# Mixer A's heads in pairs, and the value sums of six samples moved to VectorE and GpSimd

## The edit

- Mixer A's items go by pairs of heads: items i and i + 1 are the two heads of a pair on the same query tile. Both heads' scores are issued together, in pieces of 128 columns, the two heads in turn, on the two halves of the rows.
- The value sums of samples 0 and 1 (8 chunks) stay with TensorE, one chunk per two items of mixer A. Those of samples 2 to 7 (24 chunks) go to VectorE, which multiplies a chunk in place with the weights (2048 columns), and GpSimd, which adds the chunk's 8 positions (1024, 512 and 256 columns) and adds the result to the sample's accumulator (256 more). Fourteen of these chunks are placed in mixer A (`values_after`), ten in mixer B (`b_back` and the loop behind it).
- They have three places in memory of their own, one of them new (`MOD + 512`, free when the first gate panel has been used); the product chunks have the two others. Mixer B's `b_suf` is laid out anew to make room.
- The samples' first four key windows are loaded when all sums are done (`bs_acc`) and stand in the load queue behind gate panel 10 instead of 7. Gate panels 11 and 12 stand behind them.
- The final addition over partitions of samples 2 to 7 is with `ones` instead of `sel4`.

```diff
+def a_item(i):
+    return 2 * (i // (2 * NT)) + i % 2, i % (2 * NT) // 2
+VALUE_SLOTS = [0, 1, 4]
+VALUES_GATHERED = [11, 11, 10, 0, 0]
+def values_after(i):
+    return [v for v in range(14) if 3 * v // 2 + 2 == i]
...
-        vbuf = [ring + 4096, ring + 6144, W + 3072, W + 5120]
+        vbuf = [ring + 4096, ring + 6144, W + 3072, W + 5120, MOD + 512]
...
-        b_suf = [view(at, [640]) for at in (AM, MOD + 2 * D)]
+        b_suf = [(view(a, [384]), view(b, [256])) for a, b in ((AM, AM + 384), (AM + 640, MOD + 2560))]
...
-        BS_BANK = [2, 3, 2, 3]
+        bs_acc = [orow[:, b % NT, 640 + BW * (b // NT):640 + BW * (b // NT + 1)] for b in range(NS - 2)]
...
                 if n < 4:
-                    sp.wait_ge(sem["kvv_used"], 32)
+                    sp.wait_ge(sem["bs_acc"], 1)
...
-            for q in range(2, 8):
-                gate_load(q)
-            for n in range(4):
-                window_load(n)
-            for q in range(8, 13):
+            for q in range(2, 11):
                 gate_load(q)
...
+            for n in range(4):
+                window_load(n)
+            for q in range(11, 13):
+                gate_load(q)
             sp.wait_ge(sem["bs_pe"], 2)
...
+            def product_values(n):
+                if n == 0:
                     pool.wait_ge(sem["t_ps"], 17)
                     pool.wait_ge(sem["bs_dve"], 4)
                     pool.wait_ge(sem["rows_out"], 16 * 8)
+                if n >= 2:
+                    pool.wait_ge(sem["kvv_used"], n - 1)
+                page_rows(A["cache_sb_v"], view(vbuf[2 + n % 2], [2048]), n // 4, n % 4, 2 + n % 2)
+            def sum_values(v):
+                if v == 0:
+                    pool.wait_ge(sem["dense_out"], LATE_OUT - TILES)
+                    pool.wait_ge(sem["kvk_used"], 32)
+                if v == 2:
+                    pool.wait_ge(sem["fl_ps"], gate_used(0))
+                slot = VALUE_SLOTS[v % 3]
+                page_rows(A["cache_sb_v"], view(vbuf[slot], [2048]), 2 + v // 4, v % 4, slot)
+            def values_sum(v):
+                b, c = v // 4, v % 4
+                chunk = view(vbuf[VALUE_SLOTS[v % 3]], [8, BW])
+                pool.wait_ge(sem["bs_ov"], v + 1)
+                step(pool.tensor_tensor(chunk[:, 0:4, :], chunk[:, 0:4, :], chunk[:, 4:8, :], ALU.add))
+                step(pool.tensor_tensor(chunk[:, 0:2, :], chunk[:, 0:2, :], chunk[:, 2:4, :], ALU.add))
+                if c == 0:
+                    last = pool.tensor_tensor(bs_acc[b], chunk[:, 0, :], chunk[:, 1, :], ALU.add)
+                else:
+                    step(pool.tensor_tensor(chunk[:, 0, :], chunk[:, 0, :], chunk[:, 1, :], ALU.add))
+                    last = pool.tensor_tensor(bs_acc[b], bs_acc[b], chunk[:, 0, :], ALU.add)
+                step(last)
+            sum_values(0)
+            sum_values(1)
+            product_values(0)
+            product_values(1)
+            sum_values(2)
+            for v in range(24):
+                values_sum(v)
+                if v + 3 < 24:
+                    sum_values(v + 3)
+                if v < 6:
+                    product_values(v + 2)
+            pool.sem_inc(sem["bs_acc"], 1)
...
+            def bs_weighted(v):
+                b, c, slot = 2 + v // 4, v % 4, VALUE_SLOTS[v % 3]
+                if v == 0:
+                    dve.wait_ge(sem["bs_act"], 2)
+                dve.wait_ge(sem[f"gather{slot}"], 16 * (VALUES_GATHERED[slot] + v // 3 + 1))
+                chunk = view(vbuf[slot], [8, BH, HD])
+                w = bs_w[:, b, 8 * c:8 * c + 8, :].unsqueeze(3).to_broadcast([P, 8, BH, HD])
+                tt_(chunk, chunk, w, ALU.mult).then_inc(sem["bs_ov"], 1)
...
-                if i in (6, 12, 18):
-                    bs_values(i // 6 - 1)
+                for v in values_after(i):
+                    bs_weighted(v)
...
                 last.then_inc(sem["b_sum"], 1)
+                if h < 3:
+                    bs_weighted(14 + 4 * h)
                 dve.wait_ge(sem["b_e"], h + 1)
...
                 b_back(h)
+                for v in range(15 + 4 * h, min(18 + 4 * h, 24)):
+                    bs_weighted(v)
...
-                h, t = i // NT, i % NT
+                h, t = a_item(i)
                 if i >= 2:
-                    pe.wait_ge(sem["a_nm"], i - 1)
-                mm(bank[4 + i % 2][:, 0:(t + 1) * P], tt[head(h), h // 2, cols(t)], tt[head(h), 3 + h // 2, 0:(t + 1) * P],
-                   start=True, stop=True).then_inc(sem["a_s"], 1)
+                    pe.wait_ge(sem["a_nm"], i)
+                for j in range(t + 1):
+                    for two in range(2):
+                        ins = mm(bank[4 + two][:, cols(j)], tt[head(two), h // 2, cols(t)], tt[head(two), 3 + h // 2, cols(j)], start=True, stop=True)
+                        if j == t:
+                            ins.then_inc(sem["a_s"], 1)
...
-                if i + 1 < NI:
+                if i % 2 and i + 1 < NI:
                     a_scores(i + 1)
-                for n in range(4 * i // 3, 4 * (i + 1) // 3):
-                    bs_values(n)
+                if i % 2 and 3 <= i < 19:
+                    bs_values((i - 3) // 2)
...
-            pe.wait_ge(sem["bs_ov"], NS // 2)
+            pe.wait_ge(sem["bs_acc"], 1)
             for b in range(NS):
                 for hp in range(2):
-                    last = mm(bank[6][:, (2 * b + hp) * BH:(2 * b + hp + 1) * BH], bs_ov[:, b, hp * P:(hp + 1) * P], sel4, start=True, stop=True)
+                    values, pick = (bs_ov[:, b, :], sel4) if b < 2 else (bs_acc[b - 2], ones[:, 0:BH])
+                    last = mm(bank[6][:, (2 * b + hp) * BH:(2 * b + hp + 1) * BH], values[:, hp * P:(hp + 1) * P], pick, start=True, stop=True)
```

More of the change, by code:

```diff
@@ L57 @@
 b_z b_l b_lk b_after b_sum b_e b_a b_pv b_o
-    kvk_used kvv_used qb_ps as_used       as_ov as_pv as_o
-idx_ready        bs_ov q_all
+    kvk_used kvv_used qb_ps gather4       as_ov as_pv as_o
+bs_acc        bs_ov q_all
  c_x c_e c_q c_k c_lev c_cp  c_kt c_ktc c_pv c_s c_raw c_sum c_sqrt hg_out
@@ L98 @@
 IN_ORDER = [2, 0, 1, 3, 4, 5, 6]
-KEYS_GATHERED = [11, 11, 10, 0]
-ALL_GATHERED = [n + 8 for n in KEYS_GATHERED]
+ALL_GATHERED = [11 + 8, 11 + 8, 10 + 4]
 def dense_plan():
@@ L458, in late_load @@
                 if n == 0:
-                    sp.wait_ge(sem["kvv_used"], 32 + NS)
+                    sp.wait_ge(sem["kvv_used"], 8 + NS)
                 if n >= 3:
@@ L725, in late_param, with page_rows @@
                         param(w_router, A["w_router"][0].rearrange("(c p) n -> p c n", p=P))
-            pool.wait_ge(sem["idx_ready"], 1)
-            for n in range(64):
-                cache = A["cache_sb_k"] if n < 32 else A["cache_sb_v"]
+            pool.wait_ge(sem["p_ready"], 3)
+            def page_rows(cache, dst, b, c, slot):
                 src = cache[0].rearrange("n (q r) h d -> (n q) (r h d)", q=16)
-                b, c = (n % 32) // 4, n % 4
+                pool.indirect_dma_start(out=dst, out_offset=None, in_=src,
+                                        in_offset=bass.IndirectOffsetOnAxis(ap=idx_kv[:, b, c:c + 1], axis=0)).then_inc(sem[f"gather{slot}"], 16)
+            for n in range(32):
                 if n < 3:
                     pool.wait_ge(sem["h_ps"], 2 * TILES)
-                elif n < 32:
+                else:
                     pool.wait_ge(sem["kvk_used"], n - 2)
[L738 to L742, removed]
+                page_rows(A["cache_sb_k"], key_slot[n % 3].rearrange("p r n -> p (r n)"), n // 4, n % 4, n % 3)
+                if 6 <= n < 14:
+                    late_param(n - 6)
+            def product_values(n):
+                if n == 0:
                     pool.wait_ge(sem["t_ps"], 17)
@@ L1010, in a_exp @@
             def a_exp(i):
-                t = i % NT
+                _, t = a_item(i)
                 w = (t + 1) * P
@@ L1023, in _ @@
                     act.wait_ge(sem["a_pv"], i - 1)
-                w = i % NT + 1
+                w = a_item(i)[1] + 1
                 act.copy(a_prT[i % 2][:, 0:w, :], bank[6][:, 0:w * P].rearrange("p (c n) -> p c n", n=P)).then_inc(sem["a_ptc"], 1)
@@ L1036, in _ @@
             act.wait_ge(sem["a_o"], NI)
-            act.wait_ge(sem["kvv_used"], 32)
+            act.wait_ge(sem["kvv_used"], 8)
             def b_logits(h):
@@ L1076, in _ @@
                 evict(f)
-            act.wait_ge(sem["s_soft"], 1)
+            act.wait_ge(sem["s_soft"], 2)
             fn(as_p, bank[4][0:48, 0:392], ACT.Exp, bias=nm[0:48, 0:1], scale=SCALE).then_inc(sem["s_act"], 1)
@@ L1415, in _ @@
                 step(ts_(idx_kv[:, :, c], pt_sb, float(c), None, ALU.add))
-            dve.sem_inc(sem["idx_ready"], 1)
+            dve.sem_inc(sem["p_ready"], 1)
             d8 = ident[0:NS, 0:NS]
@@ L1501, in a_out, with bs_values @@
                 b = i % 2
-                c0 = i // NT * HD
+                h, t = a_item(i)
+                c0 = h * HD
```

(46 more changed lines are left out.)

## What the kernel has to compute

```python
def dilated_attention_prompt(q, k, v):      # mixer A, prompt: 512 tokens, 6 heads of 64
    # softmax(q k^T / 8) over three dilated windows, merged; times v

def stick_breaking_sample(q, k_all, v_all, bias):   # mixer B, 8 samples, 4 heads of 64
    z = jnp.einsum('bqhd,bkhd->bhqk', q, k_all) * dh ** -0.5 + bias
    a = stick_breaking_weights(z, kpos < qpos)      # one weight per sample, head, position
    return jnp.einsum('bhqk,bkhd->bqhd', a, v_all)  # the value sums

past_k = sb_k[layer][page_table].reshape(bsz, -1, B_HEADS, B_HEAD_DIM)   # 4096 positions
past_v = sb_v[layer][page_table].reshape(bsz, -1, B_HEADS, B_HEAD_DIM)

p = jnp.exp(s - m[..., None])               # inside mixer A, over 128 queries x up to 512 keys
num = jnp.einsum('bnrhij,bnjrhd->bnrhid', p, vb)
```

## Where the time went without the edit

| | us |
|---|---|
| median of 3 runs | 1528.76 (1513.09 to 1533.12) |
| the profiled execution, its own time | 1529.05 |
| its span | 1527.3 |
| TensorE busy | 1425.8 (93%) |
| VectorE busy | 944.2 (62%) |
| ScalarE busy | 337.8 (22%) |
| GpSimd busy | 499.3 (33%) |
| mean granted TensorE clock | 0.971 of full |

### One profiled run, no edit

One profiled execution on the slowest core, in us unless ns is written; L12 is line 12 of the kernel. 1 busy time (PEld: TensorE's weight loads), 2 busy tenths in 40 slices (PEclk: granted clock), 3 DMA queues, 4 the chain that ended last, 5 costly groups with the idle time before them and its releaser, 6 DMA issues.

```text
span 1527.3 us, 21130 instructions
## 1 busy us (share of the span) xinstructions
PE 1425.8 (93%) x7834; PEld 766.8 (50%) x7834; DVE 944.2 (62%) x1830; ACT 337.8 (22%) x713; POOL 499.3 (33%) x503
## 2 busy tenths in 40 slices
PE   4999999999989989999999999898999997999997
PEld 3444446777767768778745553232333332333333
DVE  4899993333233287436677847665677665776647
ACT  4111133332264323332124111110111110111120
POOL 2232100111000013100011246575677674677510
PEclk9999999999999999889999999998999998999999
DMA  9798735787523388827711589999999999999987
GB/s 343 268 325 297 275 102 202 270 291 275 187 76 125 108 276 287 267 84 259 265 57 56 207 342 418 416 418 417 400 409 419 391 419 418 400 350 405 386 343 283
DMA packets 139176, 440.47 MB, mean 288 GB/s; under 512 B 31599, under 2 KB 59627, under 8 KB 104143
## 3 DMA queue, kind: packets, MB, share of 16 engines
q0 software_dynamic: 65088, 303.29, 50.7%
q1 hardware_dynamic: 68674, 125.56, 23.8%
q10 hardware_dynamic: 5344, 10.65, 1.8%
HBM read 510.67 MB, written 45.64 MB: 364 GB/s over the span
## 4 chain that ended last, share of the span: by engine, by line
PE 55%; DMA 25%; issue 7%; POOL 5%; DVE 5%; ACT 2%; POOLq 0%; SPq 0%; ACTq 0%; DVEq 0%
PE bank L2162 15%; DMA arena<-h_rows,arena 14%; PE bank L2073 12%; DMA arena<-in_w_exp_up_dram,arena 8%; POOL arena L780 4%; PE bank L2374 4%; PE bank L2386 4%; PE bank L2541 3%; PE bank L2195 2%; PE bank L2412 1%; PE bank L2180 1%; DVE arena L1934 1%; PE bank L2313 1%; DMA arena<-in_w_in_dram 1%; PE bank L2075 1%
## 5 line engine op out<-in xcount | busy, mean ns | idle before, releaser
L1934 DVE STREAM_TRANSPOSE arena<-arena 32x256 f32<-32x256 f32 x736 | 322.3, 438 | 112.7 <-DMA arena<-h_rows,arena 102.6
L2541 PE MATMUL bank<-arena 128*64 128x512 f32 x1536 | 352.9, 611 | 39.1 <-DMA arena<-in_w_exp_up_dram,arena 38.1
L2162 PE MATMUL bank<-arena 128*128 128x260 f32 x1024 | 241.7, 393 | 0.0
L2541 PEld LDWEIGHTS bank<-arena 128*64 128x64 f32 x1536 | 110.5, 138 | 246.2 <-issue 241.6
L2162 PEld LDWEIGHTS bank<-arena 128*128 128x128 f32 x1024 | 196.2, 195 | 32.1 <-issue 0.2
L2073 PE MATMUL bank<-arena 128*128 128x512 f32 (+1 forms) x448 | 189.8, 579 | 0.0
L2566 PE MATMUL bank<-arena 128*64 128x512 f32 x768 | 173.1, 592 | 1.2 <-ACT arena L1240 0.6
L780 POOL DMA_INDIRECT arena<-in_w_exp_gate_dram,arena x96 | 96.8, 1009 | 115.9 <-issue 60.5
L2073 PEld LDWEIGHTS bank<-arena 128*128 128x128 f32 x448 | 83.5, 189 | 97.7 <-issue 90.3
L2566 PEld LDWEIGHTS bank<-arena 128*64 128x64 f32 x768 | 55.7, 136 | 110.1 <-issue 107.8
L780 POOL DMA_INDIRECT arena<-in_w_exp_down_dram,arena x96 | 95.0, 990 | 34.0 <-issue 28.6
(11 more groups left out here) (472 smaller groups left out, 1651.5 us busy)
## 6 DMA issues: line engine op xcount, KB each, us to landing
arena<-in_w_ada_dram SPq DMA_DIRECT2D x24, 1024.0 KB, 8.0
arena<-in_w_merge_gate_dram SPq DMA_DIRECT2D x16, 1024.0 KB, 6.6
arena<-expert_rows SPq DMA_DIRECT2D x16, 1024.0 KB, 13.2
arena<-in_w_in_dram SPq DMA_DIRECT2D x6, 2048.0 KB, 14.6
gate_logits<-arena ACTq DMA_DIRECT2D x32, 260.0 KB, 5.2
arena<-gate_logits SPq DMA_DIRECT2D x8, 1040.0 KB, 7.0
arena<-in_cache_swa_k_dram SPq DMA_DIRECT2D x24, 192.0 KB, 5.9
arena<-in_cache_swa_v_dram SPq DMA_DIRECT2D x24, 192.0 KB, 4.1
```

The source lines that it names most:

```text
L1934: ins = dve.transpose(xT[q][32 * n:32 * n + 32, :, 32 * r:32 * r + 32], src)
L2162: last = mm(o[:, 0:HALF], gate_place(q)[:, c, ms], hT[:, c, row_half[u % 2]], start=(c == 0), stop=(c == KC - 1))
L2541: ins = mm(bank[gu_bank[q]][r, :].rearrange("p (g n) -> p g n", g=2), xT[q][:, c, r], wgu[2 * q + lane][:, :, c, :], start=(c == 0), stop= ...
```

## On the chip

Slower: a run takes 1.0% more time than it did.

The changed kernel took 1534.3 us (median of 4 runs, 1532.05 to 1545.08); the kernel before, beside it, 1523.87 us (1513.09 to 1533.12). The ratio is 1.0105, 95% interval 1.0058 to 1.0151: slower by about 1%, where 1516 us and a small gain were forecast. With twelve more runs of the change against 29 of the kernel before the ratio was 1.0055 (1.0021 to 1.0090). So the loss is real and small, 8 to 16 us by the two ratios; with the 12.8 us of gain that were forecast, 21 to 29 us are missing.

The account below looks back on a forecast made before the run. Between 254 and 526 us the kernel was taken as bound by TensorE. Mixer A gains 14 us, mixer B nothing, less 1 to 2 for stalls and later window keys: 1528.8 - 12.8 = 1516 us, range 1499 to 1538.

Parts of the forecast that it names:

- What TensorE gets rid of: TensorE in mixers A and B: 24.3 us of value sums and 2 of scores go, at best about 26 us.
- The term of the pairing: Mixer A's scores in 128-column pieces, two heads side by side: 240 pieces cost 16.8 us against about 19, gain 2.
- That the two engines shut each other out: VectorE's product and GpSimd's additions partly exclude each other, so a chunk costs 4.7 plus 2.3, 7.0 us.
- Mixer A: 145 us foreseen: Fourteen chunks with VectorE's 47 other us make mixer A 145 us instead of 159, the gain of 14 us.
- the step that failed: Mixer B: ten chunks make 70 + 31 = 101 us, inside its 113; GpSimd should finish before mixer B does.
- losses from late gathers and from window keys loaded later: 1 to 2 us taken off the gain for first stalls, third slot free only after fill 3, and later window keys.
- The strongest way to the other side: Softmax steps double beside GpSimd: 10 us more in mixer A, 20 at the join, 1559 us; over 2% slower 0.08.
- The base: Time of the kernel before, 1528.8 us, from which the forecast gain of 12.8 us was subtracted.

## Looking back

### Why the prediction was wrong

Forecast were 1516 us, 12.8 us less than 1528.8; measured was a slowdown of 0.6 to 1.1%. The main cause: VectorE's operations with two inputs in SBUF and GpSimd's additions run one at a time, each waiting for the other's whole instruction. The prompt's softmax steps in mixers A and B are such operations and lie on a chain that TensorE waits for, so their waits lengthen the two mixers. The run that shows it best: with the 2.29 us product of every chunk replaced by a 2.28 us sum that reads one input, mixers A and B took 252.1 us together instead of 271.8 and 275.7 in the changed kernel's two profiles (266 to 270 before).

- **What TensorE gets rid of.** Foreseen at 26 us; by its busy rows it was 33: value sums 32.4 to 8.4 us, scores from about 19 to 9.9. The term of the pairing was mis-sized, 2 us for 9, because I counted the scores' records as 240 where there are 120. It did not matter much: with the pairs alone mixer A was 6 to 8 us shorter and the time was 1.0020 of before, no difference.
- **That the two engines shut each other out.** Right, and read from the row in which GpSimd's addition grew by 1.05 us beside a 1.23 us product. The timeline of the changed kernel shows the two shutting each other out in full: a product that starts 0.25 us into a 2.36 us addition takes 4.27 us instead of 2.29. The Trainium skill has this as a rule, "SBUF — State Buffer", section "Who interferes with whom": a VectorE instruction with two SBUF inputs and a GpSimd instruction that reads SBUF exclude one another for a whole instruction, and a `tensor_reduce` never takes part. By that rule the traces agree, down to the reduce that stayed within 2271 to 2287 ns.
- **Mixer A: 145 us foreseen, 148.2 measured.** The forecast added 14 chunks at 7.0 us to all of VectorE's 47. That it came close is partly luck: a chunk is more than 7.0 us, and most of the 47 shut nothing out. Alone, a chunk takes 2.29 us of product, 2.36 + 1.26 + 0.73 + 0.73 of additions and 0.95 for issuing the gather, 8.3 in all, and of VectorE's own work in mixer A only 11.8 us are two-input steps in SBUF. Added up from the shortest case of every form, with the 22 gathers issued there, the work that must run one at a time is about 133 us. The stage took 148 because TensorE stood 16.6 us before transposes, behind the softmax of the item.
- **Mixer B: the step that failed.** The forecast held that ten chunks at 7.0 us and 31 us of VectorE's own make 101 us, inside its 113, so that they cost nothing. It took 123.6 and 127.5 us instead of 109 to 112, which turned the gain into a loss: mixer A gave back 9 to 10 us instead of 14, mixer B took 12 to 18 instead of nothing. The sum was not far off. Counted like that of mixer A (ten chunks, the 7 gathers issued there, 24 us of the prompt's own two-input steps) it is about 103 us. What failed is the step from a sum that fits to no cost. The prompt's softmax of a head is a chain through VectorE, ScalarE and TensorE, and each step of it that meets an addition waits, one of 0.29 us up to 3.1. TensorE stood 18 us there instead of 7, 11.2 of them before fills whose bank ScalarE had not emptied because it stood itself behind the softmax. With the ten chunks left out mixer B was back at 112.5 us, and the whole kernel at 0.9979 of the time before instead of 1.0055 to 1.0105. Without the products it was at 112.2, without all but the last addition at 110.2. With the one-input sum in the product's place it was at 117.8: the meeting of product and addition is 6 to 10 us of the 12 to 18. The rest goes with the additions meeting the prompt's own steps, by the traces; no run takes that part away alone.
- **What the waits cost a second time.** TensorE's granted clock stood at 0.94 over both mixers, against 0.99 and 0.95 before; in second profiles of each, 0.94 and 0.91 against 1.00 and 0.98. Weighted with the stretches, the changed kernel lost 16 and 20 us of full clock there, the kernel before 7 and 2. By the record of the clock, stretches at the lower level (1.2 GHz) begin within these idle times or right behind them, as at 462.6 us, where TensorE had stood since 457.2: 31 and 41 us of them in mixers A and B, against 14 and 3 before. This is at most some 14 us of the difference, less what falls into idle time.
- **What did not matter.** I had expected losses from late gathers and from window keys loaded later. With 21 of the 24 gathers left out mixers A and B were 4 and 8 us shorter than in the changed kernel's two profiles and the ratio was still 1.0057. Behind mixer B the way to the first product of mixer C took 48 us in both kernels: the later window keys cost nothing. VectorE's waits in line for a chunk's place were my first explanation after the result; putting each burst's fourth chunk behind the next head's front cut them from 24.6 to 9.5 us and left mixer B at 124.1 us.
- **The strongest way to the other side** was named rightly, softmax steps doubling beside GpSimd, but with the loss in mixer A and at the join. It came in mixer B, where I had declared room. I also gave it 8% for 2% slower and no weight for a small loss: the range went to 1538, but the sum was placed on the gain side.
- **The base.** The sum started from 1528.8 us, the median of three runs; 29 later runs beside the experiments have 1519.5. This shifts 1516 by 9 us; the forecast of the stages is not touched by it.

### What to carry to other kernels

Work moved to VectorE and GpSimd together is to be added up as if one engine did it, wherever VectorE's operation has both inputs in SBUF: product, additions and the issuing of gathers in one sum, with the stage's own two-input steps. That sum is a lower bound and not a price, because the stage's own steps lie on a chain: in mixer B a sum of about 103 us in a stage of 109 to 112 cost 12 to 18 us, one of about 63 us cost nothing that shows. When the sum comes close to the stage, move less: with 16 of 32 chunks moved, spaced so that no product meets an addition, the kernel took 0.9921 of the time before (1508.7 us), while 24 took 1.006 to 1.011. And every wait given to TensorE is paid twice if its clock falls behind it, so a stage where it was never idle is a poor place for one more dependence.

### What was new about the hardware

- The issue of an indirect gather on GpSimd takes part in the exclusion: 0.95 us alone, 1.90 beside a two-input step of VectorE (at 455.15 us in the changed kernel), 1304 ns in the mean in the changed kernel and 1023 with the one-input operation.
- Two heads' score products on the two halves of the rows took 9.9 us for 120 records, 83 ns each, where the unpaired ones of up to 512 columns took 19 us for the same scores.
- Of a VectorE operation with one input in a PSUM bank and one in SBUF no case was lengthened: mixer A's mask addition took at most 694 ns in the changed kernel, as in the kernel before.
- A copy within SBUF reads one input and is lengthened all the same: mixer B's copy of 128 columns, 0.23 us in the kernel before, took 0.64 and 0.70 us in the changed kernel in the two of its four cases that began beside an addition. In a second profile two of them began beside the issue of a gather and took 0.23. So the test of a VectorE operation is not its number of inputs alone.
